# Decoder layer: GLU made in four token shifts on the partitions and kept in SBUF, polyphase convolution over it, stages in a new order

### Which function is being tuned?

```python
proj = x @ p['w_in'] + p['b_in']            # u | GLU value | GLU gate | gate_a | gate_b, 1024 columns each
y, h_re, h_im = s5_scan(u, ...)             # 64 groups of 16 channels, complex state of 64
z = gelu(y); za = z * sigmoid(z @ w_glu + b_glu); pa = za @ w_a_out
glu = cg[..., :1024] * jax.nn.sigmoid(cg[..., 1024:])
hist = concatenate([conv_buf, glu], axis=1); new_buf = hist[:, -30:]
cv = causal_depthwise_conv(hist, conv_w, conv_b)        # width 31
cv = silu(layer_norm(cv, ...)); pb = cv @ w_b_out + b_b_out
mix = (gate_a * pa + gate_b * pb) @ w_o + b_o
x = layer_norm(ALPHA * x + mix, ...); ff = square(relu(x @ w_ff1 + b_ff1)) @ w_ff2 + b_ff2
x = layer_norm(ALPHA * x + ff, ...)
```

### What was edited?

The GLU value and gate are made with 128x32 weights, four token shifts on the four quarters of the partitions: 8 units over tile 0 (110 columns per matmul), 16 over tiles 1 and 2 (220) and 16 over tiles 3 and 4 (218). The result stays in SBUF (G, and GSM for the samples), is no longer stored to HBM nor read back, and the convolution reads it in place: per channel chunk four phases of 8 or 9 taps over 512 columns and one unit of all 34 taps over the samples' 32 columns. Its weights (TAPS) are made by VectorE in stages U1 and C, not by GpSimd at the start. All GLU comes first, with the preparation of the windows (pre_b) in it, then both groups of u, then the convolution. The scan starts in U0 and runs on through C, GB and BO; the preparation of the output matrices (pre_c) moves from BO and GA to GA and SO. Local scan steps use one product buffer in a reserved PSUM bank and the bank plan turns over five banks until gate a.

```diff
-SROW = 39
-GOFF = 31
-GPITCH = 2112
+GPAD = 8
+NTAP = 34
+SROW = 10
+GCOLS = 524
...
+G_TILES = [(0,), (1, 2), (3, 4)]
+G_PER = [4, 2, 2]
+G_UNITS = [(0, i) for i in range(8)] + [(1, i) for i in range(16)] + [(2, i) for i in range(16)]
...
-SSM_IN = {("U0", 8): (0, 0), ("U0", 12): (0, 1), ("G2", 0): (0, 2), ("G2", 2): (0, 3)}
-SSM_IN |= {("G3", 2): (1, 0), ("G3", 4): (1, 1), ("G4", 2): (1, 2), ("G4", 4): (1, 3)}
-SSM_IN |= {("U1", 16): (2, 0), ("U1", 18): (2, 1), ("U1", 26): (2, 2), ("C", 0): (2, 3)}
-SSM_IN |= {("C", 5): (3, 0), ("C", 7): (3, 1), ("C", 14): (3, 2), ("C", 16): (3, 3)}
-SSM_IN |= {("C", 23): (4, 0), ("C", 25): (4, 1), ("C", 32): (4, 2), ("C", 34): (4, 3)}
-
-RUN_STEP = {("U0", 13): (0, 0, 1), ("U0", 14): (0, 0, 2), ("U0", 15): (0, 0, 3), ("G2", 0): (0, 0, 4)}
-RUN_STEP |= {("G2", 2 + l): (0, 1, l) for l in range(1, 5)}
-RUN_STEP |= {("G3", 5): (1, 0, 1), ("G3", 6): (1, 0, 2), ("G3", 7): (1, 0, 3), ("G4", 0): (1, 0, 4)}
-RUN_STEP |= {("G4", 5): (1, 1, 1), ("G4", 6): (1, 1, 2), ("G4", 7): (1, 1, 3), ("U1", 0): (1, 1, 4)}
-RUN_STEP |= {("U1", 17 + 2 * l): (2, 0, l) for l in range(1, 5)}
-RUN_STEP |= {("C", l): (2, 1, l) for l in range(1, 5)}
-RUN_STEP |= {("C", 7 + l): (3, 0, l) for l in range(1, 5)}
-RUN_STEP |= {("C", 16 + l): (3, 1, l) for l in range(1, 5)}
-RUN_STEP |= {("C", 25 + l): (4, 0, l) for l in range(1, 5)}
-RUN_STEP |= {("C", 34 + l): (4, 1, l) for l in range(1, 5)}
-
-PRE_C_READY = {("BO", 15): 0, ("BO", 19): 1}
-PRE_C_DVE = {("BO", 21): 0, ("BO", 29): 1, ("BO", 37): 2, ("GA", 10): 3, ("GA", 16): 4, ("GA", 22): 5, ("GA", 29): 6, ("GA", 36): 7}
-PRE_C_PE = {("BO", 26): 0, ("BO", 34): 1, ("GA", 8): 2, ("GA", 14): 3, ("GA", 20): 4, ("GA", 27): 5, ("GA", 34): 6, ("SO", 1): 7}
-
-GA_IN_BO = {6 + 2 * n: n for n in range(8)}
+SSM_IN = {("U0", 5): (0, 0), ("U0", 12): (0, 1), ("U1", 2): (0, 2), ("U1", 9): (0, 3)}
+SSM_IN |= {("U1", 25): (1, 0), ("U1", 29): (1, 1), ("C", 8): (1, 2), ("C", 11): (1, 3)}
+SSM_IN |= {("C", 21): (2, 0), ("C", 24): (2, 1), ("C", 33): (2, 2), ("C", 36): (2, 3)}
+SSM_IN |= {("GB", 8): (3, 0), ("GB", 11): (3, 1), ("GB", 21): (3, 2), ("GB", 24): (3, 3)}
+SSM_IN |= {("GB", 35): (4, 0), ("GB", 38): (4, 1), ("BO", 10): (4, 2), ("BO", 13): (4, 3)}
+
+RUN_STEP = {("U0", 13): (0, 0, 1), ("U0", 14): (0, 0, 2), ("U0", 15): (0, 0, 3), ("U1", 0): (0, 0, 4)}
...
+TAPS_AT = {("U1", 19): 0, ("U1", 23): 1}
+TAPS_AT |= {("C", 5 * c - 5): c for c in range(2, 8)}
+
+PRE_C_READY = {("GA", 8): 0, ("GA", 10): 1}
+PRE_C_DVE = {("GA", 11): 0, ("GA", 14): 1, ("GA", 19): 2, ("GA", 24): 3, ("GA", 29): 4, ("GA", 34): 5, ("GA", 39): 6, ("SO", 3): 7}
+PRE_C_PE = {("GA", 16): 0, ("GA", 20): 1, ("GA", 25): 2, ("GA", 30): 3, ("GA", 35): 4, ("GA", 39): 5, ("SO", 4): 6, ("SO", 9): 7}
+
+GA_IN_BO = {24 + 2 * n: n for n in range(8)}
...
-        def glu_store(t, c):
-            ns, npr = new_tokens(t)
-            SP.wait_ge(*D_GLU.at(t, c))
-            if t == 0 and c == 0:
-                SP.wait_ge(*gz_out.last())
-            SP.dma_start(out=gsc[128 * c:128 * c + 128, GOFF + TOK0[t]:GOFF + TOK0[t] + npr],
-                         in_=GL[:, c, 0:npr]).then_inc(*gl_out[c].inc())
-            if t == LAST:
-                SP.dma_start(out=sgsc[128 * c:128 * c + 128, :],
-                             in_=GLUS[:, c, :, :].rearrange("p s r -> p (s r)")).then_inc(*gl_out[c].inc())
-            AT["gl", t, c] = gl_out[c].last()
...
-        def x4_load(c, part):
-
-            xv, xsv = x4(c)
-            if part == 0:
-                SP.wait_ge(*AT["gl", LAST, c])
-            if c >= 2:
-                SP.wait_ge(*P_CV.at(0, 5 * (c - 2) + (1 if part == 0 else LAST)))
-            elif c == 0 and part == 0:
-                SP.wait_ge(*P_SI.at(1, 7))
-            o, n = (0, X4CUT) if part == 0 else (X4CUT, 2092 - X4CUT)
-            for s in range(4):
-                src = gsc[128 * c:128 * c + 128, s + o:s + o + n].rearrange("(j c) t -> c j t", c=32)
-                SP.dma_start(out=xv[s:128:4, :, o:o + n], in_=src).then_inc(*x4_in[part][c % 2].inc())
-                if part == 1:
-                    src = sgsc[128 * c:128 * c + 128, s:s + 621].rearrange("(j c) t -> c j t", c=32)
-                    SP.dma_start(out=xsv[s:128:4], in_=src).then_inc(*x4_in[part][c % 2].inc())
-            AT["x4", c, part] = x4_in[part][c % 2].last()
...
-        def taps(h):
-            w4 = VECS[:, V("cw4") + 128 * h:V("cw4") + 128 * h + 128].unsqueeze(2).broadcast_to([128, 128, 32])
-            i4 = IDC[:].unsqueeze(1).broadcast_to([128, 128, 32])
-            if h == 1:
-                POOL.wait_ge(*AT["cw", 0])
-            POOL.tensor_tensor(out=CWS[:].rearrange("p (n c) -> p n c", c=32), in0=i4, in1=w4,
-                               op=ALU.mult).then_inc(*G_CWT.inc(0, h))
...
+        def by_phase(key, unit, n):
+
+            b = bank(key)
+            h0, m, chunks = glu_chunks(n)
+            for kc in range(8):
+                for j, q in chunks:
+                    wm = wmat("in", unit + q // 16)
+                    for s in range(4):
+                        ins = MM(PS[32 * s:32 * s + 32, b, j * m:(j + 1) * m], lhsT=wm[:, kc, 32 * (q % 16):32 * (q % 16) + 32],
+                                 rhs=view(XB, kc * NTOT + s * NHTOT + h0, [(1, m)]), start=(kc == 0 and j == 0), stop=(kc == 7),
+                                 skip_group_check=True, tile_position=(0, 32 * s))
+            return ins
...
-        def conv(c, t):
-            nt = NT_OF[t]
-            ns, npr = new_tokens(t)
-            if t < 2:
-                PE.wait_ge(*AT["x4", c, t])
-            if t == 0:
-                if c % 4 == 0:
-                    PE.wait_ge(*AT["w", ("cw", c // 4)])
-            cw = PLACE["cw", c // 4].rearrange("p (n g m) -> p n g m", n=16, g=8)
-            xv, xsv = x4(c)
-            b = bank(("cv", 0, 5 * c + t))
-            for g in range(8):
-                for jj in range(4):
-                    op = slice(32 * jj, 32 * jj + 32)
-                    lhsT = cw[:, 4 * (c % 4) + jj, g, :]
-                    if t == LAST:
-                        rs = xsv[:, jj, :]
-                        rs = bass.AP(rs.tensor, rs.offset + 4 * g, [rs.ap[0], [SROW, NSEQ], [1, TC]])
-                        MM(PS[op, b, 0:ns].rearrange("p (s t) -> p s t", t=TC), lhsT=lhsT, rhs=rs,
-                           start=(g == 0), stop=False, skip_group_check=True, tile_position=(0, 32 * jj))
-                    ins = MM(PS[op, b, ns:nt], lhsT=lhsT, rhs=xv[:, jj, TOK0[t] + 4 * g:TOK0[t] + 4 * g + npr],
-                             start=(g == 0 and t < LAST), stop=(g == 7), skip_group_check=True,
-                             tile_position=(0, 32 * jj))
-            ins.then_inc(*P_CV.inc(0, 5 * c + t))
+        def conv(c, p):
+            b = bank(("cv", 0, 5 * c + p))
+            if p == 0:
+                PE.wait_ge(*D_TAP.at(0, c))
+            for p_ in (p,) if p < 4 else range(4):
+                nk = 9 if p_ < 2 else 8
+                for k in range(nk):
+                    for jj in range(4):
+                        op = slice(32 * jj, 32 * jj + 32)
+                        lhsT = TAPS[:, c % 2, jj, 4 * k + p_, :]
+                        if p < 4:
+                            ins = MM(PS[op, b, :], lhsT=lhsT, rhs=G[:, 4 * c + jj, GPAD + 4 - k:GPAD + 516 - k], start=(k == 0),
+                                     stop=(k == nk - 1), skip_group_check=True, tile_position=(0, 32 * jj))
+                        else:
+                            ins = MM(PS[op, b, 32 * p_:32 * p_ + 32].rearrange("p (s h) -> p s h", h=2), lhsT=lhsT,
+                                     rhs=GSM[:, 4 * c + jj, :, SROW - 2 - k:SROW - k], start=(k == 0 and p_ == 0),
+                                     stop=(k == nk - 1), skip_group_check=True, tile_position=(0, 32 * jj))
+            ins.then_inc(*P_CV.inc(0, 5 * c + p))
...
+            by_phase(("ga_", 0, n), 2, n)
+            by_phase(("gb_", 0, n), 4, n).then_inc(*P_GLU.inc(0, n))
+            for e in ENTRY_TR.get(n, ()):
+                entry_tr(e)
+            pre_b("G", n)
...
-        def glu(t, c):
-            ns, npr = new_tokens(t)
-            a = bank_tokens(BANK["ga_", t, c], t)
-            g = fours(SG[:, c % 2, 0:NT_OF[t]])
-            DVE.wait_ge(*A_SG.at(t, c))
-            if t > 0:
-                DVE.wait_ge(*AT["gl", t - 1, c])
-            if t == LAST:
+        def glu(n):
+            h0, m, chunks = glu_chunks(n)
+            b = BANK["ga_", 0, n]
+            DVE.wait_ge(*A_SG.at(0, n))
+            if G_UNITS[n] == (2, 0):
                 DVE.wait_ge(*AT["hist"])
-                dv(DVE.scalar_tensor_tensor(out=fours(GNEW[:, c, :]), in0=a[:, 0:32, :], scalar=V("b_in", 8 + c),
-                                            in1=g[:, 0:32, :], op0=ALU.add, op1=ALU.mult))
-                DVE.tensor_copy(out=GLUS[:, c, :, GOFF:GOFF + TC], in_=GNEW[:, c, :].rearrange("p (s t) -> p s t", t=TC))
```

(203 more changed lines are left out.)

482 lines of the change are left out of this document (202 added, 280 removed).

### What does the profiler show before the change?

One profiled execution on the slowest core, in us unless ns is written; L12 is line 12 of the kernel. 1 busy time (PEld: TensorE's weight loads), 2 busy tenths in 40 slices (PEclk: granted clock), 3 DMA queues, 4 the chain that ended last, 5 costly groups with the idle time before them and its releaser, 6 DMA issues.

```text
span 1515.4 us, 30048 instructions; the slowest of 8 cores (1494.4 to 1515.4 us)
## 1 busy us (share of the span) xinstructions
PE 1274.7 (84%) x11094; PEld 700.4 (46%) x11094; DVE 881.4 (58%) x1647; ACT 474.0 (31%) x839; POOL 397.8 (26%) x605
## 2 busy tenths in 40 slices
PE   3667778767567798999689997898999999999994
PEld 2336645555344443455454544454445445544442
DVE  6764486636454877686115798876332332335786
ACT  3336324222223677136543001123004203202231
POOL 4448165745888810000000000000000000001343
PEclk9889999889779989999989999999999999999998
DMA  9745622388994311256891352002304104103112
GB/s 251 169 103 150 190 84 99 96 267 239 272 247 152 68 41 28 56 142 207 238 209 42 111 153 57 28 1 56 56 8 77 29 1 83 30 1 82 58 80 74
DMA packets 67196, 164.25 MB, mean 108 GB/s; under 512 B 15199, under 2 KB 40991, under 8 KB 58701
## 3 DMA queue, kind: packets, MB, share of 16 engines
q1 hardware_dynamic: 59565, 113.86, 24.7%
q0 software_dynamic: 4752, 34.83, 13.0%
q10 hardware_dynamic: 2736, 13.63, 2.7%
HBM read 159.86 MB, written 38.72 MB: 131 GB/s over the span
## 4 chain that ended last, share of the span: by engine, by line
PE 59%; DVE 16%; issue 9%; ACT 6%; DMA 5%; SPq 3%; DVEq 1%; POOL 0%; ACTq 0%; POOLq 0%
PE PS L1249 19%; PE PS L1267 16%; PE PS L1258 7%; PE PS L1456 4%; PE PS L1281 4%; DMA WSL<-winsc 2%; PE PS L1331 2%; DMA X<-sgsc 2%; SPq L892 1%; ACT L1514 1%; DVE R L2260 1%; PE PS L1306 1%; ACT CVN L1514 1%; PE PS L1375 1%; SPq L852 1%
## 5 line engine op out<-in xcount | busy, mean ns | idle before, releaser
L1267 PE MATMUL PS<-WSL,H 128*128 128x512 bf16 x1088 | 241.5, 379 | 9.2 <-DVE H L2218 9.2
L1064 POOL DMA_DIRECT2D WSL<-wall x25 | 14.0, 559 | 751.2 <-PE PS L1267 312.1
L1514 ACT ACTIVATE H<-PS,VECS 128x432 bf16<-128x432 f32 (+1 forms) x160 | 98.4, 622 | 311.3 <-PE PS L1249 311.3
L1258 PE MATMUL PS<-XB,WSL 128*128 128x440 bf16 (+1 forms) x800 | 165.6, 363 | 34.0 <-ACT G L1514 11.2
L1267 PEld LDWEIGHTS PS<-WSL,H 128*128 128x128 bf16 x1088 | 106.0, 98 | 138.5 <-issue 11.2
L2292 DVE TENSOR_TENSOR R<-PS,R 128x512 f32<-128x512 f32 x136 | 94.0, 691 | 124.5 <-PE PS L1267 124.5
L2218 DVE TENSOR_TENSOR H<-H 128x432 bf16<-128x432 bf16 (+1 forms) x160 | 70.0, 447 | 127.4 <-ACT H L1514 126.6
L1258 PEld LDWEIGHTS PS<-XB,WSL 128*128 128x128 bf16 x800 | 78.1, 99 | 112.3 <-issue 48.2
L1249 PE MATMUL PS<-X,WSL 128*128 128x432 bf16 (+1 forms) x640 | 122.6, 353 | 5.6 <-DVE X L2274 5.6
L1249 PE MATMUL PS<-X,WS 128*128 128x432 bf16 (+1 forms) x640 | 119.6, 347 | 0.0
L1258 PE MATMUL PS<-XB,W 128*128 128x440 bf16 (+1 forms) x480 | 102.0, 366 | 7.0 <-DVE GL L1984 7.0
(11 more groups left out here) (223 smaller groups left out, 1995.3 us busy)
## 6 DMA issues: line engine op xcount, KB each, us to landing
WSL<-wall POOLq DMA_DIRECT2D x25, 1024.0 KB, 11.0
WSL<-winsc ACTq DMA_DIRECT2D x11, 1024.0 KB, 10.8
X<-gsc SPq DMA_DIRECT2D x32, 303.0 KB, 7.9
XS<-xp SPq DMA_DIRECT2D x15, 512.0 KB, 9.5
R<-xp SPq DMA_DIRECT2D x15, 512.0 KB, 5.6
yp<-R SPq DMA_DIRECT2D x15, 512.0 KB, 2.7
X<-gsc SPq DMA_DIRECT2D x32, 220.0 KB, 9.0
WA<-winsc SPq DMA_DIRECT2D x5, 1024.0 KB, 5.0
```

Source lines behind the costliest of these rows:

```text
L1258: ins = MM(shifts(b, t), lhsT=wm[:, kc, o4 * 128:(o4 + 1) * 128], rhs=x[:, kc], start=(kc == 0), stop=(kc == 7))
L1267: ins = MM(PS[:, b, :], lhsT=cols(act, 128 * r, 128)[:, kc, :], rhs=wm[:, kc, :], start=(kc == 0 and bias is None), stop=(kc == 7))
L1514: return ACT.activation(out=out, in_=in_, func=func, bias=bias, scale=scale)
```

### What were the times without the change?

| | before |
|---|---|
| time, median of 3 executions (lowest to highest) | 1518.54 us (1518.22 to 1645.51) |
| the profiled execution, span of its slowest core (no other time was kept for it) | 1515.4 us, cores 1494.4 to 1515.4 |
| TensorE matmul / weight load busy | 1274.7 us (84%) / 700.4 us (46%) |
| VectorE / ScalarE / GpSimd busy | 881.4 (58%) / 474.0 (31%) / 397.8 us (26%) |
| chain that ended last | PE 59%, DVE 16%, issue 9%, ACT 6%, DMA 5% |
| VectorE busy in slices 14, 15, 16 of 40 (492 to 606 us) | 8, 7, 7 tenths |
| DMA busy in slices 9 to 12 (303 to 455 us) | 8, 9, 9, 9 tenths |
| granted TensorE clock in slices 11 and 12 (379 to 455 us) | 7, 7 tenths |

### What was expected?

Up to the convolution TensorE was taken to set the time, idling for windows, input and instructions. Added and removed terms summed to -7 us, taken as -13 for work leaving the start: 1505 us, range 1450 to 1565.

### Did it help?

Change in run time: +8.1%.

The changed kernel takes 1639.37 us against 1519.2 us before (four executions of each): slower by 8.1%, ratio 1.081 with a 95% interval of 1.078 to 1.084. The profiled execution spans 1638.5 us. Some executions of any of these kernels run at a lower clock and are some per cent longer; every ratio here is taken over the others.

| stage | before | after | |
|---|---|---|---|
| up to the first matmul of the convolution (G0 to G4, U0, U1) | 355.3 | 393.9 | +38.6 |
| of this u (U0 and U1) | 123.9 | 97.7 | -26.2 |
| convolution C | 128.1 | 117.0 | -11.1 |
| gate b and the LayerNorm, GB | 89.5 | 138.6 | +49.1 |
| branch b projection, BO | 87.1 | 104.1 | +17.0 |

A forecast was written before the change was run, and what follows sets the result against it.

The forecast's parts named there:

- the scan of the last tiles now lands there: +10: Slices 14 to 16, where VectorE was 8, 7 and 7 tenths busy: the moved scan adds 10 us.
- the rough estimate of -34 for the other idle stretches of GLU and u: GLU and u: idle stretches on VectorE, on ScalarE and in u's instruction waits shrink, roughly -34 us.
- +23 us of matmuls: GLU: 640 matmuls taking 120 us become 6,144, of which 4,096 take 107 us and 2,048 take 36.
- +35 us of instruction waits: GLU's small matmuls: instruction waits at u's rate would add 48 us; taken as +35.
- a discount because DMA would be quieter: GLU's instruction waits: put at +35 us instead of the 48 at u's rate, DMA being quieter here.
- The 110-column matmuls: GLU: 2,048 matmuls put at 0.07 us for four, the time of four 128-column ones, 36 us in all.
- the windows' wait: Windows fetched from HBM, 38.0 us of waits: mostly go without the GLU round trip, -30 us.
- the 13.3 us for the convolution's input: Before the convolution: TensorE's input waits go without the GLU round trip through HBM, -13 us.
- gone from GpSimd's start: Start of the kernel: pool's taps and scratch stores leave it; a little more allowed, taking the sum from -7 to -13.
- The samples' matmuls: Convolution: samples go from 256 to 1,088 small matmuls, about +14 us at 0.07 us for four.
- The clock: Slices 11 and 12, granted clock 7 tenths, where most window and input waits lie: fewer waits give -12 us.

### Why was the prediction wrong?

The prediction was 1505 us, range 1450 to 1565, with 0.28 for slower; measured were 1639.

**The main cause.** The change lets the scan of the last tiles run on into gate b (the stage of gate b's matmuls, with the convolution's LayerNorm) and branch b (the projection behind it). VectorE makes that LayerNorm, and it already was the fullest engine after TensorE (72 of 89.5 us). The scan's local steps put 36 us on it in gate b, and GpSimd's carries beside it slow its LayerNorm operations to 831 and 622 ns; before the change they took 712 and 486 ns, and with the carries left out 612 and 383. VectorE becomes busy for 122 us of a stage that takes 138.6. ScalarE then waits 30 us instead of 5 for the LayerNorm's variance, empties no banks, and TensorE stands. With the local steps of these two stages and the carries of the last three tiles left out together, the kernel fell by 63 of the 123 us that it had lost; with the steps alone left out it fell by 42, with the carries alone by 31.

**The step that failed** is the term "the scan of the last tiles now lands there: +10". It saw that VectorE was 8, 7 and 7 tenths busy there, but did not set the work that arrives against the 2 to 3 tenths that were free. In gate b some eleven steps arrive by the trace, of four operations of 0.8 us each, 36 us busy where 18 us were idle, and 12.8 of these 18 were waits for ScalarE in the LayerNorm's chain. In branch b eight more, over fewer columns, take 18 us; there the preparation of the output matrices left at the same time. The two stages grew by 66 us. The step was off by more than 50 us and alone took the forecast to the wrong side. Nor did it ask what GpSimd, moved along with the scan, does to VectorE.

**That step explains less than half of the miss.** By stages, the forecast of 13 us faster was made of -23 us up to the end of the convolution (all terms but the scan's), +10 for gate b and branch b, and nothing for what follows. Measured were +27.5, +66 and +29.5. So two more steps failed. One is the rough estimate of -34 for the other idle stretches of GLU and u. TensorE's waits of that kind (for VectorE, for ScalarE, and for instructions in u) went from 67 to 58 us only: for instructions in u from 18 to 7, for ScalarE from 7 to 3, but for VectorE from 42 to 48. The other is that the stages behind branch b were left at nothing.

**GLU by small matmuls** was about right in its sum, in part by luck. The prediction put it at +23 us of matmuls and +35 us of instruction waits. The latter was the rate of u's small matmuls, 15.9 us in 2,048, or 48 us for GLU's 6,144, with a discount because DMA would be quieter. The waits measured 48.1 us, the figure without the discount, but the rate was not even. With 110 columns and a DMA share of 0.51 they were 33.0 us in 2,048 matmuls, twice u's rate; with 218 and 220 columns and a DMA share of 0.13, 15.1 us in 4,096, half of it. In u itself they fell from 15.9 to 5.8 us, as the DMA share fell from 0.61 and 0.66 to 0.25 and 0.39. So the discount pointed the right way where DMA was quiet, and where it was not, the waits were more than forecast. No run separates the columns from the DMA share. With 128x128 matmuls in place of the small ones the GLU stage became 53 us shorter and the kernel 49, against 58 of both terms: no instruction waits, 26 us less of busy TensorE, but 20 us more of waits for VectorE's work on the entry. The 110-column matmuls themselves were no surprise: at full clock 127 took 1.73 us (0.054 us for four, supposed were 0.07). Between the early stalls, where the granted clock was 0.50 to 0.53 (about its 1.2 GHz level), they took 3.1 us.

**What was removed** was mostly as forecast at its place: the windows' wait fell from 38.0 to 2.2 us, and the 13.3 us for the convolution's input went. But the convolution became only 11 us shorter, not the some 34 to which the terms that fall there add up, since it now waits 20.9 us for its weights. VectorE makes them in that stage, 35.6 us for 24 of 32 pieces, while it also runs 43 us of local steps. The prediction counted this work as gone from GpSimd's start, and not as new on VectorE. The samples' matmuls were put at +14 us, and this came out by another way: 136 of them take 1.4 us, so 11 for all 1,088 in place of about 4 before, and 7.8 us of instruction waits stand in front of them, where the convolution had some 2 before.

**The clock** was to return 12 us by fewer waits. It went down instead: the granted clock was 0.79 in gate b against 0.94 before, and 0.938 to 0.910 over the span of the profiled cores, in the same stages in which TensorE stood more. With steps and carries out it was 0.93 in gate b again. It is not the cause of gate b's length: with GLU by 128x128 matmuls gate b ran at 0.76, TensorE was busy for 98.1 us of it instead of 91.3, and it took 138.4 us, with the small matmuls 138.6. That the clock follows TensorE's standing idle is read from these rows and was not tested.

**Left open.** With steps and carries out, gate b is still 11 us over before. Of these 6.7 are the scan's window products, TensorE work that moved there from stages ahead of it, and some 4 are waits, mostly for ScalarE. And gate a and the stages behind it, each 15 us longer in the profiled cores, stayed so in every run: there the first output matrices come 10.3 us late from VectorE (2.5 before), and a wait for the scan's stored states grew from 3.9 to 12.3 us. Both belong to work that the change moved later, the preparation of the output matrices and the end of the scan. These were read from the trace and not tested.

### What carries over to other kernels?

When work moves from one stage to another, add it up for each engine at the place where it arrives: busy time there plus what comes must stay under the stage's length, or the stage grows by at least the excess. Here VectorE became 122 us busy in a stage of 89.5, and the stage went to 138.6. This holds for the second-fullest engine too, and an average busy share of 7 or 8 tenths leaves less room than it says if the idle time is waiting in a chain through two engines (here 12.8 of 18 us). Then do the same for the stages behind, which here lost another 30 us. Cutting 128x128 matmuls into 32-column ones keeps the columns but multiplies the instructions: in GLU 640 matmuls became 6,144, and that cost 49 us though TensorE's column work was the same.

### What did the runs show of the hardware?

- VectorE operations with both inputs in SBUF slow down beside GpSimd: 383 to 622 ns (440 bf16 elements), 612 to 831 ns (bf16 by f32), 618 to 718 ns (f32), with GpSimd busy for 4 and for 87 us of gate b. Those with one input in PSUM (352 f32 elements) did not: 793 and 792 ns. In the convolution stage the same ones took 815 to 834 ns, with GpSimd busy there for 76 us and for 91; why they are slower there is open.
- Small matmuls wait for instructions, most where DMA is busy: 127 matmuls of 110 columns ran 3.1 us and then stood 1.9 to 4.4 us while the DMA share was 0.93 or more, up to 59.3 us. At a share of 0.13, with 218 or 220 columns, most stalls were 0.3 to 0.9 us, one 3.8. With 8 matmuls a bank there were none.
